# A mixture-of-experts encoder block on one core: where the loads of W2 stand in the queue of weight loads

## The chip, the cores and the metric

The kernel runs on one core of a Trainium2 chip. The metric is the time on the device in microseconds (us). Before the change three runs took 1417.34, 1419.44 and 1419.64 us; the median is 1419.44 us. One further execution was recorded by the profiler; all rows below are from it.

## The reference

One encoder layer over 512 tokens of width 1024, everything in float32:

- `n = RMSNorm(x)`, one projection, then two mixers side by side: dilated sliding-window attention over half of the columns, gated linear attention over the other half; `x = x + concat([a, g]) @ W_out`.
- A mixture of experts: `h = RMSNorm(x)`; a router chooses 4 of 32 experts for each token, with softmax gates over the four. For a token given to expert e, `hh = h @ w1[e] + b1[e]` (1024 to 2048 columns); the even columns are cut at 7, the odd ones to -7..7, `act = glu * sigmoid(1.702 * glu) * (lin + 1)`, `y = act @ w2[e] + b2[e]` (1024 to 1024). The four `y`, each times its gate, are added to the token's `x`.
- A last RMSNorm gives the output.

The weights of one expert are 8 MB of W1 and 4 MB of W2. All 32 experts are read, some 400 MB of the 454 MB that the kernel moves.

## The kernel before

Nothing is planned at run time except which expert a block takes. Each engine runs its own list of instructions in order, and lists wait for one another by semaphores. SP (SyncE) issues the weight loads, all on one hardware queue; GpSimd issues the gathers and scatters of token rows on its own software queue.

*Until the loop.* The mixers end in the output projection, four token tiles `t` of two halves `n` (names `("wo", t, n)`; TensorE, L711). For each tile the residual `x` is added, normed, scored by the router and ranked, so that a table says which tokens stand in which of 96 slots of each expert. SP stores each tile's normed rows `h` to `hn_d` (L435) and its `x` rows to `sum_d` (L436), each as ScalarE finishes `h`. GpSimd waits for the four stores of `h` (`s_hst`) and for the table (`s_tabr`, from VectorE's L1458), makes indices (L893) and gathers the rows of expert 0, and then of expert 1, from `hn_d` (L901, three DMAs each). VectorE turns gathered rows so that TensorE can use them (L1465, in `next_tokens`).

*The loop over blocks.* A block is one expert with its 96 slots; there are 32 here, and TensorE's loop runs two at a time (`q` = 0, 1). W1 has two buffers, `W1[0]` and `W1[1]`, each in four pieces (quarters `k` = 0 to 3, 2 MB, a semaphore each); W2 has one buffer in two halves (`f` = 0, 1, 2 MB each). TensorE's block is `hidden` (L804, W1) and then `product` (L811, W2). Hidden starts when the turned tokens are there (`s_xt`); product waits for each half of W2 (`s_w2[f]`). As TensorE is done with a piece it counts up `s_used`: four times in hidden, after product's group (2, 0) for half 0 and at the end for half 1. On SP, round b of the loop (L468 to L482) loads the b1 and b2 rows of expert b+1, then, each behind its `s_used`, the four pieces of W1 for expert b+2 (L459, into the buffer that block b uses) and the two halves of W2 for expert b+1 (L464). After 30 rounds the last W2 is loaded (L490 to L492).

On VectorE, block g ends with `next_tokens(g + 2)`: it waits for b1 of the next block (`s_b1`) and its gathered rows (`s_gath`), turns the rows (L1465), spreads b1, and only then adds b2 to the three parts of y (L1535), which ScalarE scales by the gates and GpSimd scatters with an add into `sum_d` (L963).

*The first loads of W1 and W2.* `W1[0]` and half of `W1[1]` are loaded during the output projection. The rest of `W1[1]` and all of W2 lie on memory that this stage still uses: W2 on `W_out`, quarter 3 of `W1[1]` on the mixers' output, both free when `("wo", 3, 1)` is done; quarter 2 on the router's operands, free when the table is done. L437 to L446 load them.

Of the kernel before, what the change touches and what calls it, by code (L numbers as in the profile page):

```python
# [17 lines left out]
NT, NK = SEQ // P, D // P  # L18
# [10 lines left out]
NF = FF // P  # L29
# [3 lines left out]
NG = SLOTS // GR  # L33
# [111 lines left out]
def encoder_block(nc, x, norm1_g, norm2_g, bg_f, bg_b, gla_g, w_in, rel_bias, wg_f, wg_b, w_out, router_w, router_b,  # L145
# [3 lines left out]
    def sem(name):  # L149
        return ctx.enter_context(nc.semaphore(name))  # L150
# [6 lines left out]
    def view(at, *shape, parts=P, dt=F32):  # L157
        n = int(np.prod(shape))
        assert at + n <= SIZE
        a = mem[0:parts, at:at + n]  # L160
        if dt is not F32:
            a = a.bitcast(dt)
        if len(shape) == 2:
            a = a.rearrange("p (a b) -> p a b", a=shape[0])
        if len(shape) == 3:
            a = a.rearrange("p (a b c) -> p a b c", a=shape[0], b=shape[1])
        if len(shape) == 4:
            a = a.rearrange("p (a b c d) -> p a b c d", a=shape[0], b=shape[1], c=shape[2])
        return a
# [3 lines left out]
    W2 = view(32768, NF, D)  # L173
# [138 lines left out]

    jobs = pre_jobs()
    index = {name: j for j, (name, _, _) in enumerate(jobs)}
    emptied, before = [], []
    count, last = {"v": 0, "a": 0}, {}
    for j, (_, e, b) in enumerate(jobs):
        count[e] += 1
        emptied.append(count[e])
        before.append(last.get(b))  # L320
        last[b] = j
# [6 lines left out]
    def wait_empty(eng, *names):  # L328

        most = {}  # L330
        for n in names:
            j = index[n]
            most[jobs[j][1]] = max(most.get(jobs[j][1], 0), emptied[j])
        for e, v in most.items():
            eng.wait_ge(bank_empty[e], v)

    def wait_full(eng, name):
        eng.wait_ge(bank_full, index[name] + 1)
# [28 lines left out]
    s_w2 = [sem(f"w2_half{f}_loaded") for f in range(2)]  # L367
    s_used = sem("weight_slot_used")
    s_idx, s_gath, s_yst = sem("indices_copied"), sem("tokens_gathered"), sem("y_added")
# [18 lines left out]
    @block.sync  # L388
    def _(sp):
        for t in range(NT):  # L390
            sp.dma_start(X[:, t, :], x[t * P:(t + 1) * P, :]).then_inc(s_x[t], 16)
        wv = w_in.rearrange("(k p) n -> p k n", p=P)

        def load_win(name, off, w=512):
            sp.dma_start(win[name], wv[:, :, off:off + w]).then_inc(s_win[name], 16)

        load_win("gqk", OFF_GQK)
        sp.dma_start(OH, const_rel).then_inc(s_oh, 16)
        load_win("gz", OFF_GZ, 32)
        load_win("aq", OFF_AQ)  # L400
        sp.dma_start(CF[:, P:NCF], const_f[:, P:NCF]).then_inc(s_const, 16)
        sp.dma_start(CIt, const_i).then_inc(s_const, 16)
        load_win("ak", OFF_AK)
        load_win("gv", OFF_GV)
        wait_full(sp, ("gqk", 3))
        load_win("av", OFF_AV)
        wait_full(sp, ("aq", 3))
        load_win("go", OFF_GO)


        wait_full(sp, ("o", NT - 1, 1))
        sp.dma_start(RWs, router_w.rearrange("(k p) e -> p k e", p=P)).then_inc(s_rw, 16)
        sp.dma_start(G2, bass.AP(norm2_g.tensor, 0, [[0, P], [1, D]])).then_inc(s_rw, 16)
        sp.dma_start(SEL.rearrange("p a b -> p (a b)"), const_late).then_inc(s_rw, 16)
        sp.dma_start(RB, bass.AP(router_b.tensor, 0, [[0, P], [1, E]])).then_inc(s_rw, 16)
        sp.dma_start(WO, w_out.rearrange("(k p) n -> p k n", p=P)).then_inc(s_wo, 16)

        def static_w1(q, k):
            sp.dma_start(W1[q][:, 2 * k:2 * k + 2, :],
                         w1[q].rearrange("(p k) n -> p k n", k=NK)[:, 2 * k:2 * k + 2, :]).then_inc(s_w1[q][k], 16)  # L420


        wait_full(sp, ("pv", NP - 1))
        for k in range(NK // 2):
            static_w1(0, k)
        static_w1(1, 0)
        wait_full(sp, ("gT", HG - 1))
        static_w1(1, 1)
        sp.wait_ge(s_tz, 16)
        sp.dma_start(B1Q[::GR, :], b1[0, :].rearrange("(j n) -> j n", j=NJ)).then_inc(s_b1, 16)  # L430
        sp.dma_start(B2Q[::GR, :], b2[0, :].rearrange("(j n) -> j n", j=NJ)).then_inc(s_b2, 16)
        rows = sum_d.ap().rearrange("(t p j) n -> t p (j n)", p=P, j=NJ)
        for t in range(NT):
            sp.wait_ge(s_hn, t + 1)
            sp.dma_start(hn_d[t * P:(t + 1) * P, :], HN[t % 2]).then_inc(s_hst[t], 16)  # L435
            sp.dma_start(rows[t], X[:, t, :]).then_inc(s_acc0, 16)  # L436
        wait_full(sp, ("wo", NT - 1, 1))  # L437
        for f in range(2):
            sp.dma_start(W2[:, 4 * f:4 * f + 4, :],
                         w2[0].rearrange("(p f) n -> p f n", f=NF)[:, 4 * f:4 * f + 4, :]).then_inc(s_w2[f], 16)  # L440

        sp.wait_ge(s_gath, 16 * NG)
        static_w1(1, 3)
        wait_empty(sp, ("rep",))
        sp.wait_ge(s_pay, NT)
        static_w1(1, 2)  # L446

        sp.wait_ge(s_emap, 1)
        sp.wait_ge(s_cmap, 1)
        pairs = sp.value_load(EMAP[0:1, N_PAIRS:N_PAIRS + 1], min_val=E // 2 - 1, max_val=E // 2 - 1 + HALF)  # L450

        def load_b1(e):
            sp.dma_start(B1Q[::GR, :], b1[bass.ds(e, 1), :].rearrange("e (j n) -> (e j) n", j=NJ)).then_inc(s_b1, 16)

        def load_b2(e):
            sp.dma_start(B2Q[::GR, :], b2[bass.ds(e, 1), :].rearrange("e (j n) -> (e j) n", j=NJ)).then_inc(s_b2, 16)

        def load_w1(q, k, e):
            sp.dma_start(W1[q][:, 2 * k:2 * k + 2, :],  # L459
                         w1[bass.ds(e, 1), :, :].rearrange("e (p k) n -> (e p) k n", k=NK)[:, 2 * k:2 * k + 2, :]  # L460
                         ).then_inc(s_w1[q][k], 16)

        def load_w2(f, e):
            sp.dma_start(W2[:, 4 * f:4 * f + 4, :],  # L464
                         w2[bass.ds(e, 1), :, :].rearrange("e (p f) n -> (e p) f n", f=NF)[:, 4 * f:4 * f + 4, :]
                         ).then_inc(s_w2[f], 16)

        with sp.Fori(0, pairs) as i:  # L468
            for q in range(2):
                e1 = sp.value_load(EMAP[0:1, bass.ds(2 * i + (q + 1), 1)], min_val=0, max_val=E - 1)  # L470
                sp.wait_ge(s_b1p, 2 * i + (q + 1))
                load_b1(e1)
                sp.wait_ge(s_b2p, 2 * i + (q + 1))
                load_b2(e1)
                e2 = sp.value_load(EMAP[0:1, bass.ds(2 * i + (q + 2), 1)], min_val=0, max_val=E - 1)
                for k in range(NK // 2):

                    sp.wait_ge(s_used, 2 * USES * i + (USES * q + k + 1))
                    load_w1(q, k, e2)
                for f in range(2):  # L480
                    sp.wait_ge(s_used, 2 * USES * i + (USES * q + NK // 2 + f + 1))
                    load_w2(f, e1)  # L482


        e1 = sp.value_load(EMAP[0:1, bass.ds(2 * pairs + 1, 1)], min_val=0, max_val=E - 1)
        sp.wait_ge(s_b1p, 2 * pairs + 1)
        load_b1(e1)
        sp.wait_ge(s_b2p, 2 * pairs + 1)
        load_b2(e1)
        for f in range(2):  # L490
            sp.wait_ge(s_used, 2 * USES * pairs + (NK // 2 + f + 1))
            load_w2(f, e1)  # L492
        sp.wait_ge(s_b1p, 2 * pairs + 2)
        sp.dma_start(B1Q[::GR, :], b1[0, :].rearrange("(j n) -> j n", j=NJ)).then_inc(s_b1, 16)
        sp.wait_ge(s_b2p, 2 * pairs + 2)
        sp.dma_start(B2Q[::GR, :], b2[0, :].rearrange("(j n) -> j n", j=NJ)).then_inc(s_b2, 16)
        sp.dma_start(FG, bass.AP(final_g.tensor, 0, [[0, P], [1, D]])).then_inc(s_fg, 16)
        sp.wait_ge(s_yst, 96 * pairs + 96)
        for t in range(NT):
            sp.dma_start(XF[:, t, :], rows[t]).then_inc(s_yl[t], 16)  # L500
        for t in range(NT):
            sp.wait_ge(s_fin, t + 1)
            sp.dma_start(out[t * P:(t + 1) * P, :], XF[:, t, :]).then_inc(s_out, 16)
        sp.wait_ge(s_out, 16 * NT)
# [1077 lines left out]
```

## Time and profile before

| | us |
|---|---|
| profiled execution, its own time | 1418.72 |
| its span, first to last instruction | 1416.9 |
| TensorE busy (matmuls) | 1338.5 (94%) |
| of it line 804 / line 811 | 666.9 / 341.6 |
| VectorE / ScalarE / GpSimd busy | 526.6 / 225.0 / 343.5 |
| chain that ended last: TensorE / DMA | 56% / 38% |

The last line is the one to begin with: the profile follows the work back from the last instruction, at each step to what released it. A high busy share of an engine says little by itself, as the stages have different limits. [...]

### The profile page before, as it was taken

What the parts mean: (1) busy time and instruction counts of PE and PEld (TensorE: products, weight loads), DVE (VectorE), ACT (ScalarE), POOL (GpSimd) and SP (SyncE); (2) the same over time, 40 slices, a digit from 0 to 9 for tenths busy, and PEclk for the clock granted to TensorE, in tenths of its full rate; (3) what the DMA queues carried; (4) which work ended last, traced back from release to release, by engine and by line L of the source; (5) the groups of instructions that cost most, each with busy time, mean ns of one, the idle gap of its engine ahead of it and who ended that gap; (6) DMA issues with size and microseconds to landing.
All of it is one profiled execution on the core that took longest, in us unless ns stands there. A gap on an engine that the chain in (4) does not pass through costs nothing.

```text
span 1416.9 us, 32951 instructions
## 1 busy us (share of the span) xinstructions
PE 1338.5 (94%) x13669; PEld 565.2 (40%) x13669; DVE 526.6 (37%) x1332; ACT 225.0 (16%) x452; POOL 343.5 (24%) x486
## 2 busy tenths in 40 slices
PE   6999989899699999999999999999999999999993
PEld 3444445555233433333334433333333443333331
DVE  2052443424434433333444333333443333333344
ACT  2052244424101011000000100000000000000002
POOL 2000000013522233322222333222222333322222
PEclk9999999999799999999999999999999999999997
DMA  9310000391799999999999999999999999999943
GB/s 320 111 63 0 27 27 1 143 384 62 306 380 417 416 420 416 417 411 414 413 416 417 417 415 416 413 412 412 413 414 414 415 413 412 411 404 412 367 152 127
DMA packets 62470, 454.04 MB, mean 320 GB/s; under 512 B 15443, under 2 KB 24471, under 8 KB 37868
## 3 DMA queue, kind: packets, MB, share of 16 engines
q1 hardware_dynamic: 41324, 432.31, 73.6%
q0 software_dynamic: 19760, 17.60, 5.8%
q10 hardware_dynamic: 1360, 3.78, 0.8%
q8 instruction: 17, 0.28, 0.1%
q14 instruction: 9, 0.07, 0.0%
HBM read 443.75 MB, written 19.05 MB: 327 GB/s over the span
## 4 chain that ended last, share of the span: by engine, by line
PE 56%; DMA 38%; DVE 2%; ACT 1%; issue 1%; POOL 1%; SPq 0%; DVEq 0%; POOLq 0%; ACTq 0%
DMA mem<-in_w 37%; PE bank L811 18%; PE bank L804 16%; PE bank L548 6%; PE bank L541 6%; PE bank L711 4%; PE bank L639 1%; PE bank L590 1%; ACT mem L976 1%; PE bank L678 1%; PE bank L685 1%; DMA mem<-in_x 1%; PE bank L725 0%; PE bank L664 0%; PE bank L612 0%
## 5 line engine op out<-in xcount | busy, mean ns | idle before, releaser
L804 PE MATMUL bank<-mem 128*32 128x512 f32 x6144 | 666.9, 593 | 9.5 <-DVE mem L1465 9.5
L804 PEld LDWEIGHTS bank<-mem 128*32 128x32 f32 x6144 | 195.5, 110 | 461.4 <-issue 455.9
L811 PE MATMUL bank<-mem 128*32 128x256 f32 x6144 | 341.6, 379 | 20.4 <-DMA mem<-in_w 20.4
L811 PEld LDWEIGHTS bank<-mem 128*32 128x32 f32 x6144 | 193.4, 110 | 176.5 <-DMA mem<-in_w 36.5
L1511 DVE TENSOR_TENSOR mem<-bank,mem 128x512 f32<-128x512 f32 x96 | 63.7, 663 | 460.1 <-PE bank L804 460.1
L963 POOL DMA_INDIRECT sum_d<-mem x96 | 152.9, 1592 | 18.4 <-issue 18.4
L1147 ACT ACTIVATE mem<-mem 128x256 f32<-128x256 f32 x96 | 43.3, 451 | 665.6 <-DVE mem L1512 665.6
L951 POOL COPY mem<-mem 128x3 f32 x32 | 5.8, 180 | 566.7 <-issue 566.7
L901 POOL DMA_INDIRECT mem<-hn_d,mem x102 | 106.1, 1040 | 32.5 <-issue 32.4
L1153 ACT ACTIVATE mem<-mem 128x256 f32<-128x256 f32 x96 | 48.8, 508 | 275.2 <-DVE mem L1535 264.5
L1535 DVE TENSOR_TENSOR mem<-bank,mem 128x256 f32<-128x256 f32 x96 | 40.3, 420 | 123.2 <-PE bank L811 123.2
L548 PE MATMUL bank<-mem 128*128 128x512 f32 x192 | 85.6, 599 | 0.0
L541 PE MATMUL bank<-mem 128*128 128x512 f32 x192 | 83.3, 593 | 1.5 <-ACT mem L1001 1.5
L1465 DVE STREAM_TRANSPOSE mem<-mem 128x256 f32<-128x256 f32 x99 | 56.5, 622 | 31.6 <-DMA mem<-in_b 25.6
L910 POOL TENSOR_TENSOR mem<-mem 128x512 f32<-128x512 f32 x8 | 10.1, 1267 | 230.5 <-DVE mem L1365 230.5
L1521 DVE STREAM_TRANSPOSE mem<-mem 128x256 f32<-128x256 f32 x96 | 62.8, 654 | 3.3
L877 POOL TENSOR_TENSOR mem<-mem 128x1 f32<-128x1 f32 x134 | 61.7, 461 | 3.4
L711 PE MATMUL bank<-mem 128*128 128x512 f32 x128 | 58.0, 598 | 1.2 <-ACT mem L976 1.2
L541 PEld LDWEIGHTS bank<-mem 128*128 128x128 f32 x192 | 36.2, 190 | 48.0 <-issue 47.2
L548 PEld LDWEIGHTS bank<-mem 128*128 128x128 f32 x192 | 35.5, 190 | 46.7 <-issue 45.5
L1515 DVE SCALAR_TENSOR_TENSOR mem<-mem 128x256 f32<-128x256 f32 x96 | 41.0, 427 | 12.0
L976 ACT ACTIVATE mem<-bank 128x512 f32<-128x512 f32 x52 | 28.6, 599 | 99.2 <-PE bank L541 58.2
(202 smaller groups left out, 682.9 us busy)
## 6 DMA issues: line engine op xcount, KB each, us to landing
mem<-in_w SPq DMA_DIRECT2D x192, 2048.0 KB, 23.1
mem<-in_w_in SPq DMA_DIRECT2D x6, 2048.0 KB, 13.7
mem<-in_w_out SPq DMA_DIRECT2D x1, 4096.0 KB, 15.6
mem<-rel_d ACTq DMA_DIRECT2D x8, 448.0 KB, 5.5
mem<-in_x SPq DMA_DIRECT2D x4, 512.0 KB, 5.8
hn_d<-mem SPq DMA_DIRECT2D x4, 512.0 KB, 3.3
sum_d<-mem SPq DMA_DIRECT2D x4, 512.0 KB, 4.4
mem<-sum_d SPq DMA_DIRECT2D x4, 512.0 KB, 5.5
```

The lines of the kernel that those rows point to most:

```text
L541: m = pe.matmul(b[:, :], w[:, k, c * P:(c + 1) * P], NTt[:, k, :], start=k == 0, stop=k == NK - 1)
L548: m = pe.matmul(b[:, :], NTt[:, k, t * P:(t + 1) * P], w[:, k, :], start=k == 0, stop=k == NK - 1)
L711: m = pe.matmul(b[:, :], MIX[:, k, t * P:(t + 1) * P], WO[:, k, n * 512:(n + 1) * 512], start=k == 0, stop=k == NK - 1)
L804: m = pe.matmul(bank[r][GR * j:GR * (j + 1), :], XT[:, r, k, :], W1[q][:, k, 512 * j:512 * (j + 1)], start=k == 0, stop=k == NK - 1)
L811: m = pe.matmul(bank[3 + r][GR * j:GR * (j + 1), 0:256], ATT[:, r, 2 * f2 + c, :], W2[:, 2 * f2 + c, 256 * j:256 * (j + 1)], start=f2 == 0 ...
L877: pool.tensor_tensor(held[:, 2 + n:3 + n], held[:, 0:1], held[:, 1:2], ALU.add)
L901: pool.indirect_dma_start(out=XG[:, r, :], out_offset=None, in_=quarters, in_offset=bass.IndirectOffsetOnAxis(GI[:, r:r + 1], 0), bounds_c ...
L963: pool.indirect_dma_start(out=sum_d.ap(), out_offset=bass.IndirectOffsetOnAxis(SI[:, r:r + 1], 0), in_=YN[:, r, :], in_offset=None, bounds ...
L1153: act.activation(YN[:, r, :], YB[:, r, :], ACT.Copy, scale=GTC[:, r:r + 1]).then_inc(s_yn, 1)
L1465: v.transpose(XT[:, r, :, :], XG[:, r, :].rearrange("p (i k) -> p k i", k=NK)).then_inc(s_xt, 1)
L1511: step(v.tensor_tensor(z, bank[r][:, :], B1T, ALU.add))
L1521: v.transpose(ATT[:, r, :, :], ACTV[:, r, :].rearrange("p (i f) -> p f i", f=NF)).then_inc(s_at, 1)
```

## The change

Two edits on SP's list. In the loop, the loads of W2 for expert b+1 stand between the second and the third quarter of W1 for expert b+2; the last two quarters no longer wait for `s_used` of their own, as the waits for W2 come later in TensorE's order. Before the loop, half 0 of the first W2 is issued as soon as `("wo", 3, 1)` is done, ahead of the last tile's stores; half 1 and quarter 3 of `W1[1]` follow the stores; quarter 3 no longer waits for the first gather (`s_gath`). Quarter 2 keeps its waits.

```diff
--- before.py
+++ after.py
@@ -430,17 +430,21 @@
         sp.dma_start(B1Q[::GR, :], b1[0, :].rearrange("(j n) -> j n", j=NJ)).then_inc(s_b1, 16)
         sp.dma_start(B2Q[::GR, :], b2[0, :].rearrange("(j n) -> j n", j=NJ)).then_inc(s_b2, 16)
         rows = sum_d.ap().rearrange("(t p j) n -> t p (j n)", p=P, j=NJ)
-        for t in range(NT):
+
+        def static_w2(f):
+            sp.dma_start(W2[:, 4 * f:4 * f + 4, :],
+                         w2[0].rearrange("(p f) n -> p f n", f=NF)[:, 4 * f:4 * f + 4, :]).then_inc(s_w2[f], 16)
+
+        for t in range(NT):
+            if t == NT - 1:
+                wait_full(sp, ("wo", NT - 1, 1))
+                static_w2(0)
             sp.wait_ge(s_hn, t + 1)
             sp.dma_start(hn_d[t * P:(t + 1) * P, :], HN[t % 2]).then_inc(s_hst[t], 16)
             sp.dma_start(rows[t], X[:, t, :]).then_inc(s_acc0, 16)
-        wait_full(sp, ("wo", NT - 1, 1))
-        for f in range(2):
-            sp.dma_start(W2[:, 4 * f:4 * f + 4, :],
-                         w2[0].rearrange("(p f) n -> p f n", f=NF)[:, 4 * f:4 * f + 4, :]).then_inc(s_w2[f], 16)
-
-        sp.wait_ge(s_gath, 16 * NG)
+        static_w2(1)
         static_w1(1, 3)
+
         wait_empty(sp, ("rep",))
         sp.wait_ge(s_pay, NT)
         static_w1(1, 2)
@@ -473,13 +477,16 @@
                 sp.wait_ge(s_b2p, 2 * i + (q + 1))
                 load_b2(e1)
                 e2 = sp.value_load(EMAP[0:1, bass.ds(2 * i + (q + 2), 1)], min_val=0, max_val=E - 1)
-                for k in range(NK // 2):
-
+
+
+                for k in range(NK // 4):
                     sp.wait_ge(s_used, 2 * USES * i + (USES * q + k + 1))
                     load_w1(q, k, e2)
                 for f in range(2):
                     sp.wait_ge(s_used, 2 * USES * i + (USES * q + NK // 2 + f + 1))
                     load_w2(f, e1)
+                for k in range(NK // 4, NK // 2):
+                    load_w1(q, k, e2)
 
 
         e1 = sp.value_load(EMAP[0:1, bass.ds(2 * pairs + 1, 1)], min_val=0, max_val=E - 1)
```

## Rows read from the trace of the kernel before

**Rows 1.** Chain that ended last, in order of time: start, us, what.
```profile
375.40 22.77 PE bank L804 x192
...
656.20 20.60 PE bank L804 x192
676.80 10.41 PE bank L811 x192
687.37 24.61 DMA mem<-in_w
712.02 7.16 PE bank L811 x128
...
1354.94 7.11 PE bank L811 x128
1362.06 15.49 PE bank L804 x144
```
**Rows 2.** Waits: engine line <- releaser: us in total, times, longest us.
```profile
DVE mem L1465 <- DMA mem<-in_b: 25.6, 21, 1.7
...
PE bank L811 <- DMA mem<-in_w: 20.4, 21, 1.4
```
**Rows 3.** Windows: PE, PEld, DVE, ACT, POOL busy; clock; DMA share, GB/s.
```profile
712.00:1340.00 628.00, 609.80 (x7524) 242.58 (x7528) 230.83 (x562) 56.25 (x117) 184.72 (x258) 1.00 1.02 413
```
**Rows 4.** Timeline of SP: start, us of the issue, engine, line, transfer.
```profile
357.52 0.32 SPq L435 DMA_DIRECT2D hn_d<-mem  x1
...
373.51 0.80 SPq L419 DMA_DIRECT2D mem<-in_w  x2
...
386.07 0.36 SPq L459 DMA_DIRECT2D mem<-in_w  x1
388.07 0.34 SPq L459 DMA_DIRECT2D mem<-in_w  x1
...
405.28 0.34 SPq L464 DMA_DIRECT2D mem<-in_w  x1
408.73 0.33 SPq L464 DMA_DIRECT2D mem<-in_w  x1
```
**Rows 5.** Issue to landing of the loads issued at 386.07, 388.07 and 408.73.
```profile
DMA to landing us min/median/max: 8.7/8.7/8.7
...
DMA to landing us min/median/max: 15.3/15.3/15.3
...
DMA to landing us min/median/max: 16.2/16.2/16.2
```
**Rows 6.** Timeline of VectorE in block 10; in brackets its wait before.
```profile
712.28 1.72 DVE L1465 STREAM_TRANSPOSE mem<-mem 128x256 f32<-128x256 f32 x3 [1.05 <-DMA mem<-in_b]
```
**Rows 7.** Timeline between the output projection and the loop, TensorE, GpSimd, VectorE.
```profile
351.92 1.94 PE L711 MATMUL bank<-mem 128*128 128x512 f32 x4
...
366.36 0.21 POOL L893 TENSOR_TENSOR mem<-mem 128x3 int32<-128x3 int32 x1 [4.48 <-DVE mem L1458]
...
373.59 1.67 DVE L1465 STREAM_TRANSPOSE mem<-mem 128x256 f32<-128x256 f32 x3 [5.98 <-DMA mem<-hn_d,mem]
```
**Rows 8.** DMA queues (packets, MB, share): 371 to 373, 375 to 380, 380 to 386.
```profile
q0 software_dynamic: 144, 0.27, 37.3%
q1 hardware_dynamic: 25, 0.15, 17.9%
...
q1 hardware_dynamic: 118, 1.90, 89.7%
...
q0 software_dynamic: 229, 0.25, 12.4%
```
**Rows 9.** Issue to landing: L435 first tile, L435 last tile, L963 in all.
```profile
DMA to landing us min/median/max: 15.5/15.5/15.5
...
DMA to landing us min/median/max: 2.7/2.7/2.7
...
DMA to landing us min/median/max: 3.7/15.5/19.9
```

## The prediction

> **What bounds the kernel now.** I read the chain of waits first. Behind the first gather it holds only TensorE and the weight loads. Block 0 (one expert) starts at 375.40 us; block 9 still ends on TensorE alone (676.80 + 10.41); from block 10 on each block hands over to a load: the wait that began at 687.37 ends at 711.98, and the last at 1354.94, after which 7.11 us of products lead straight to block 31 at 1362.06 [rows 1]. From there to the span's end, 1416.9, are 54.8 us with no weight load in the chain. The table of waits names the late piece: TensorE waits at line 811 (second product) 21 times for a weight load, in sum 20.4 us, and VectorE waits as often for the b1 row before the next tokens are turned [rows 2]. The DMA engines are full in that stretch, share 1.02 [rows 3].
>
> So the loop has two paces. W2's second half for block b (call it f1(b); the first f0(b); the W1 quarters of block b are k0(b) to k3(b)) landed for block 1 at 408.73 + 16.2 = 424.9 [rows 4, 5] and for block 30 at 1354.94 [rows 1]: 930.0 / 29 = 32.07 us a block, six loads of 5.35. TensorE alone needs 20.60 + 10.41 = 31.0 (the chain's unstalled lines [rows 1]). The reader is to see that the end is set by when a continuous stream of loads began, what is in it up to the last load that somebody waits for, and how much work follows that load. TensorE has 1.1 us a block to spare.
>
> **The change part by part.** *Loop order.* Before, the queue holds k0, k1, k2, k3(b+2), f0, f1(b+1); after, k0, k1(b+2), f0, f1(b+1), k2, k3(b+2). Same bytes; no instruction is added. Three things follow.
>
> First, the head. f0(1) may not be issued before block 0 has used f0(0): 405.28 in the trace [rows 4]. Before, the queue had k2(2), k3(2) to move till then. After, it holds nothing: k1(2) landed at 388.07 + 15.3 = 403.4 [rows 4, 5], and the stream restarts with f0(1). A load into an empty queue takes 8.7 us from issue to landing (k0(2) [rows 5]), so f0(1) lands at 414.0; f1(1), k2(2), k3(2) follow at 5.4 each ((424.9 - 403.4) / 4), the last at 430.1. Before, these same four loads were through at 424.9. The stream is 5.2 us late. Bounds: 1.9 if the restart costs nothing beyond 5.4; 8.4 if the first load meets what k1(2) met (it landed 8.6 behind k0(2), 3.2 over 5.4). I take 5.2, whose row is the same kind of load in the same place. Afterwards the stream stays fed: f0(2) becomes issuable 31 us after f0(1), about 436.3, and the queue wants it at 430.1 + 2 x 5.4 = 440.9, less the 3.3 us (8.7 - 5.4) from issue to first data; the margin grows 1.1 us a block.
>
> Second, who is waited for. SP issues b1(g+1) at the head of its next round, so it stands behind everything issued before it. Today that is f1(g); VectorE's turn of the next tokens starts 0.26 us after TensorE's wait for f1 ends (712.28 against 712.02 [rows 6, 1]). After, k2 and k3(g+1) stand in between, and VectorE's code waits for b1 before the turns. W2's wait goes (f1 now lands two loads, 10.7 us, earlier against the rest), and what is late next is b1: block g+1 starts 0.26 + 1.72 + 0.1 = 2.1 us after k3(g+1), instead of 7.1 us after f1(g). Behind the waiting turn on VectorE stand the b1 spread and the three additions of b2, and behind those ScalarE's gate scaling and GpSimd's scatter; they slip by up to 5 us into a block in which nobody needs them before its own products, some 20 us on. On SP, k2 and k3(b+2) now stand behind W2's two waits; they land 2 us before their block starts, and hidden asks for k2 only half-way, 10 us later. The loads ahead of block 31 are the same set both times (all but f0, f1(31)), so this saves 7.1 - 2.1 = 5.0.
>
> Third, the rate of 32.07 is kept: 5.2 late, 5.0 saved, block 31 at +0.2.
>
> *Issue around the last tile.* W1[1]'s third and fourth quarters go out up to 14 us sooner (373.51 before [rows 4]), which buys nothing: block 1 needs them 33 us into the loop, and the stream's restart hangs on block 0. f0(0) is issued when the last output product ends, 351.92 + 1.94 = 353.86 [rows 7], ahead of the last tile's store of h (357.52 [rows 4]) on one queue. By 8.7 it lands at 362.6; the store then takes its 2.7 [rows 9], 365.3, and GpSimd needs it only when the token table is ready, 366.36 [rows 7]. Cost nothing, cover 1.1 us; each us that the load takes longer is a us on the gather. The first tile's store shows that this queue does hold a store back: 15.5 us behind six loads [rows 9].
>
> Then the gather itself: its indices are made at 366.36, its data turned from 373.59 [rows 7], and that starts block 0. Before, the loads ran out just then: in 371 to 373 GpSimd's queue moved its 144 packets [rows 8]. After, f1(0), k3(1) and, as soon as the late entries are counted, k2(1) are queued: 362.6 plus the two stores plus three loads of 5.4 is past 379. The nearest row is the second gather, the same bytes with loads beside it: 375 to 380 lists SP's queue alone, though it was issued; 229 packets (the overflow entries among them) lie in 380 to 386 [rows 8], six us instead of two. I take **4.0** and call it d. Bounds: -1 (the first gather too met the tail of a load) to 15.5 - 3.7 = 11.8, what loads do to GpSimd's scatter in the loop [rows 9]. All of d is paid: TensorE idles until the gather is turned, block 0 shifts, and with it 405.28 and the stream. [...]
>
> **Sum.** +5.2 - 5.0 + 4.0 = +4.2. The profiled execution took 1418.72 us (span 1416.9), 0.7 below the median 1419.44; against its own time 1418.7 + 4.2 = **1422.9 us**, +0.3%.
>
> **Rivals.**
> (A) *The gather is hidden anyway*, d near 0: its packets are small and the loads may not hold them. Then +0.2: 1418.9, no change. For it: 25 packets of the loads shared the first gather's stretch [rows 8] and it still took two us. Against: the second gather's six us, the scatter's 15.5 [rows 8, 9].
> (B) *Faster.* Two forms. The stream of loads gets quicker: it ran at 31.90 a block from 424.9 to 711.98, and at 32.15 from there to 1354.94; without the W2 stall, 20 blocks at 0.25 would give back 5.0, so 1417.9 with d = 4 and 1413.9 with d = 0. Or b1 isn't held behind k2 and k3, W2 stays the last wait, and the start is 7.1 us after an f1(30) that lands 10.7 earlier: +5.2 - 10.7 + 4.0 = -1.5, 1417.2, with d = 0 1413.2. Against the second: b1's wait follows f1's by 0.26 us, 21 times. [...]
> (C) *Clearly slower*: f0(0) holds up the store of h and so the gather's issue. If the store lands as late as tile 0's, 357.52 + 15.5 = 373.0, that is 6.7 past 366.36, and with d = 4 the total is 1429.6. It decides from 1.1 us of delay on.
> (D) *The order doesn't do what it says*: line 811 keeps its 21 waits. That is B's second form, at 1417.2.
>
> **Chances.** Forecast 0.50 (of it 0.38 above +2.8 us, 0.12 below), A 0.23 (all but 0.03 no change), B 0.15 (both forms pass -2.8 only with d below some 2.5; that part alone is counted here: 0.14 faster, with larger d they lie in A), C 0.12. 0.2%, what a measurement of this kernel can tell from no change, is 2.8 us. Faster 0.14, within 0.2% 0.33, slower 0.53. The range: 1416.5 leaves out B's far ends, 1428.0 most of C.
>
> **What would show it.** Start of line 804 near 379.4, VectorE's wait for the first gather 4 us longer; no wait of line 811 for a load; instead line 804 waiting about 24 times, 1.1 us each, from about block 8 (7.3 us of slack at block 2 over 1.1), for the turn at line 1465, and that line waiting for b1 some 6 us a block; a hole in the DMA before the first W2 issue at line 464. Wrong if line 811 still waits, if block 0 starts by 376, or if block 31 starts before 1361.

## The result, and the profile after

The changed kernel took 1424.24 us in the median of 6 runs (1422.23 to 1425.48), the kernel before 1417.91 beside it: ratio 1.0045, 95% interval 1.0034 to 1.0056, that is 6.4 us slower (4.8 to 7.9). In a second series it was 1.0045 again (1.0031 to 1.0059). Its profiled execution is the quickest of the first six, 1422.23 us with a span of 1420.5, so the traces below show 3.6 us of the loss and the runs show more.

The transition, in the timeline of SP of the kernel after (start, us of the issue; L435 is W2's half, L443 and L444 the last tile's stores, L419 W1's quarters, L463 and L468 the loop's W1 and W2, L457 b1):

```profile
353.07 0.33 SPq L435 DMA_DIRECT2D mem<-in_w  x1
356.71 0.32 SPq L443 DMA_DIRECT2D hn_d<-mem  x1
...
357.55 0.49 SPq L435 DMA_DIRECT2D mem<-in_w  x1
358.08 9.14 SPq L419 DMA_DIRECT2D mem<-in_w  x2
...
389.75 1.69 SPq L463 DMA_DIRECT2D mem<-in_w  x2
408.33 4.21 SPq L468 DMA_DIRECT2D mem<-in_w  x2
412.74 0.85 SPq L463 DMA_DIRECT2D mem<-in_w  x2
414.43 0.60 SPq L457 DMA_DIRECT2D mem<-in_b  x1
```

GpSimd's index instruction and TensorE's first matmul of block 0 in the same trace (in brackets the wait before it):

```profile
365.55 0.21 POOL L900 TENSOR_TENSOR mem<-mem 128x3 int32<-128x3 int32 x1 [4.48 <-DVE mem L1465]
...
379.08 22.11 PE L811 MATMUL bank<-mem 128*32 128x512 f32 x192 [13.98 <-DVE mem L1472]
```

From index to block 0 it is 13.5 us; before it was 375.40 - 366.36 = 9.0 [rows 1, 7]. SP's queue now moves loads right through the gather. DMA queues of the kernel after in 369 to 378 us (packets, MB, share):

```profile
q1 hardware_dynamic: 234, 3.56, 94.1%
q0 software_dynamic: 144, 0.27, 8.0%
```

The same 144 packets of GpSimd's queue took two us beside 25 packets before [rows 8].

The waits of the kernel after (us in total, times, longest), which answer to [rows 2]:

```profile
DVE mem L1472 <- DMA mem<-in_b: 142.4, 26, 6.6
...
PE bank L811 <- DVE mem L1472: 35.1, 22, 14.0
...
DVE mem L1472 <- DMA mem<-hn_d,mem: 10.5, 1, 10.5
```

The second product (now L818) waits for no load any more. In its place hidden (L811) waits for the turned tokens, 14.0 us once for the first gather and 21 times about 1.0, and the turn waits for b1, 5.5 us a time. The chain's last two blocks (start, us, what; compare [rows 1]):

```profile
1301.49 20.81 PE bank L811 x192
1322.29 10.40 PE bank L818 x192
...
1335.31 28.69 DMA mem<-in_b
1364.11 0.21 DVE mem L1472
...
1365.85 15.70 PE bank L811 x144
```

b1's row of 8 KB is 28.69 us under way behind the weight loads issued before it; it lands at 1364.00, and block 31 starts 1.85 us later. From block 0 to block 31 it is 1365.85 - 379.08 = 986.8 us, and before 1362.06 - 375.40 = 986.7 [rows 1]. So in this trace the loop's new order has traded one wait for another at the same pace, and what was lost lies ahead of block 0.

### The profile page after: what moved, and what is told of

Its sections match the earlier page's. It is cut to its first block, busy times and chain, and to the rows that moved or that the text cites. A ratio compares the mean times of both kernels' runs of the same rounds, so it can differ in the third digit from the quotient of the medians.

```text
span 1420.5 us, 32891 instructions
## 1 busy us (share of the span) xinstructions
PE 1338.0 (94%) x13669; PEld 571.8 (40%) x13669; DVE 521.9 (37%) x1332; ACT 219.8 (15%) x452; POOL 343.6 (24%) x486
## 4 chain that ended last, share of the span: by engine, by line
PE 67%; DMA 24%; DVE 3%; issue 2%; SPq 2%; ACT 1%; POOL 1%; DVEq 0%; POOLq 0%; ACTq 0%
PE bank L811 30%; DMA mem<-in_b 22%; PE bank L818 15%; PE bank L555 6%; PE bank L548 6%; PE bank L718 4%; DVE mem L1472 1%; PE bank L646 1%; PE bank L597 1%; ACT mem L983 1%; PE bank L685 1%; PE bank L692 1%; SPq L463 1%; DMA mem<-hn_d,mem 1%; PE bank L732 0%
## 5 line engine op out<-in xcount | busy, mean ns | idle before, releaser
L811 PE MATMUL bank<-mem 128*32 128x512 f32 x6144 | 666.9, 593 | 35.1 <-DVE mem L1472 35.1
L811 PEld LDWEIGHTS bank<-mem 128*32 128x32 f32 x6144 | 196.7, 110 | 489.8 <-issue 471.6
L818 PE MATMUL bank<-mem 128*32 128x256 f32 x6144 | 337.4, 379 | 0.0
L818 PEld LDWEIGHTS bank<-mem 128*32 128x32 f32 x6144 | 198.8, 110 | 146.4 <-issue 19.2
L1154 ACT ACTIVATE mem<-mem 128x256 f32<-128x256 f32 x96 | 43.2, 450 | 646.7 <-DVE mem L1519 646.7
L1160 ACT ACTIVATE mem<-mem 128x256 f32<-128x256 f32 x96 | 43.6, 501 | 304.1 <-DVE mem L1542 294.1
L1542 DVE TENSOR_TENSOR mem<-bank,mem 128x256 f32<-128x256 f32 x96 | 35.9, 413 | 30.5 <-PE bank L818 30.5
```

Of the source, the lines that this page charges most:

```text
L811: m = pe.matmul(bank[r][GR * j:GR * (j + 1), :], XT[:, r, k, :], W1[q][:, k, 512 * j:512 * (j + 1)], start=k == 0, stop=k == NK - 1)
L818: m = pe.matmul(bank[3 + r][GR * j:GR * (j + 1), 0:256], ATT[:, r, 2 * f2 + c, :], W2[:, 2 * f2 + c, 256 * j:256 * (j + 1)], start=f2 == 0 ...
L1160: act.activation(YN[:, r, :], YB[:, r, :], ACT.Copy, scale=GTC[:, r:r + 1]).then_inc(s_yn, 1)
```

## The experiments

Theory: the early W1 quarters beside the first gather cost some 4.5 us; the loop's order costs nothing net, as b1 takes the place of W2. Rival: the loop's order is the loss, or the end is set by the sum of the loads whatever stands where. Each ratio is to the kernel before, run on the same chip; 1417 us times it gives the us.

**1. The loop's order alone** (loads ahead of the loop as before).

```diff
-                for k in range(NK // 2):
+                for k in range(NK // 4):
                     sp.wait_ge(s_used, 2 * USES * i + (USES * q + k + 1))
                     load_w1(q, k, e2)
...
+                for k in range(NK // 4, NK // 2):
+                    load_w1(q, k, e2)
```

> The loop's new order alone, the loads ahead of the loop as before. Theory (all of the loss is the first gather among loads): +0.2 us against the kernel before, within -2 to +2; block 0 starts where it did, 375.4 or so; no wait of the second product for a load, some 22 waits of the first product for the turned tokens; block 31 starts 986 to 988 us after block 0. Rival (the new order in the loop is the loss): +4 to +6 with block 0 unmoved, block 31 starting 990 us or more after block 0.

Measured: 1418.56 us, ratio 1.0010 (1.0001 to 1.0019), +1.4 us. Its waits, and the start of block 31 in its chain:

```profile
DVE mem L1466 <- DMA mem<-in_b: 142.6, 26, 6.5
...
PE bank L805 <- DVE mem L1466: 30.4, 22, 9.4
```
```profile
1362.25 15.70 PE bank L805 x144
```

Block 0 starts at 375.04, so it is 987.2 us between the two blocks and no wait of the product. The theory holds, though not at its centre of +0.2: a small loss of 0.1 to 2.7, not the 4 to 6 of the rival.

**2. The early issue alone** (the loop's order as before; the edit is the change's first half).

> The early issue alone, the loop's order as before. Theory: block 0 starts 4 to 4.5 us later behind GpSimd's index instruction than before, the loop's stream of loads starts that much later, the second product keeps its 20 or so waits, the whole kernel is 4 us slower (+3 to +6). Rival (loop order is the loss, or the pieces that are issued early pay the gather back): within 1 us of the kernel before, or faster.

Measured: 1421.72 us, ratio 1.0033 (1.0021 to 1.0045), +4.7. The index, block 0, the product's waits and block 31 in its trace:

```profile
366.02 0.21 POOL L899 TENSOR_TENSOR mem<-mem 128x3 int32<-128x3 int32 x1 [4.48 <-DVE mem L1464]
...
379.68 22.34 PE L810 MATMUL bank<-mem 128*32 128x512 f32 x192 [14.10 <-DVE mem L1471]
```
```profile
PE bank L817 <- DMA mem<-in_w: 19.8, 21, 1.5
```
```profile
1365.36 15.49 PE bank L810 x144
```

Block 0 starts 379.68 - 366.02 = 13.7 us after the index, the product keeps its 21 waits, and block 31 starts 985.7 us after block 0. 1.4 + 4.7 makes 6.1 of the 6.4 of both. Most of the loss is this half.

**3. and 4. b1 and b2 ahead of the late quarters of W1**, in the changed kernel and in the loop's order alone. The first block's rows are loaded ahead of the loop, and the loads at the head of each round go.

```diff
-                sp.wait_ge(s_b1p, 2 * i + (q + 1))
-                load_b1(e1)
-                sp.wait_ge(s_b2p, 2 * i + (q + 1))
-                load_b2(e1)
...
                 for f in range(2):
                     sp.wait_ge(s_used, 2 * USES * i + (USES * q + NK // 2 + f + 1))
                     load_w2(f, e1)
+                sp.wait_ge(s_b1p, 2 * i + (q + 2))
+                load_b1(e2)
+                sp.wait_ge(s_b2p, 2 * i + (q + 2))
+                load_b2(e2)
                 for k in range(NK // 4, NK // 2):
                     load_w1(q, k, e2)
```

> The changed kernel with the b1 and b2 rows of a block issued ahead of the third and fourth quarter of its W1, nothing else. Theory (b1 behind two quarters of W1 is the last wait): the wait for b1 shrinks to under 2 us a block, the second product waits for W2 again some 20 times, block 31 starts 5.5 us earlier than in the changed kernel, so about 1 us faster than the kernel before (-2.5 to +1). Rival (the first product's wait has another cause, as the gathered rows or the DMA engines' pace): no change against the changed kernel, +4 to +6.

> The loop's new order with b1 and b2 ahead of the third and fourth quarter, and the loads ahead of the loop as before. Theory: 5.2 us late at the head, 10.7 less in front of the last load that is waited for, no loss at the gather: 5.5 us faster than the kernel before (-3.5 to -7), faster than both. Rival (what sets the end is the sum of the loads, wherever b1 stands): 0 to +1 us.

Measured: 1417.30 us, 1.0003 (0.9994 to 1.0012), and 1412.64 us, 0.9970 (0.9959 to 0.9981). Against the same kernel without the edit (1.0045 and 1.0010) that is 5.9 and 5.7 us, where 5.5 was expected. The waits of the first of the two:

```profile
DVE mem L1473 <- DMA mem<-in_b: 21.9, 17, 2.2
...
PE bank L819 <- DMA mem<-in_w: 17.2, 17, 1.6
```

The product waits for W2 again, 17 times, and the turn waits for b1 only 1.3 us a time. Where b1 stands in the queue decides which wait is last.

**5. W1 behind the gather again**, W2's halves left around the last tile's stores.

```diff
         static_w2(1)
+        sp.wait_ge(s_gath, 16 * NG)
         static_w1(1, 3)
```

> The changed kernel, with the wait for the first gather put back in front of the third quarter of the second W1 (and so of the fourth); W2's halves stay around the last tile's stores. Theory (the W1 quarters run beside the gather; W2 is through by then, landed at about 369.5 while the gather's packets begin near 370): block 0 starts 8.5 to 9.1 us after GpSimd's index instruction instead of 13.5, the kernel is 1 to 1.5 us slower than the one before, as with the loop's order alone. Rival (it is W2's early halves and the stores behind them that hold the gather): 13.5 us stay, +6.

Measured: 1416.27 us, 0.9997 (0.9988 to 1.0006). Index and block 0 in its timeline:

```profile
365.51 0.21 POOL L901 TENSOR_TENSOR mem<-mem 128x3 int32<-128x3 int32 x1 [4.47 <-DVE mem L1466]
...
373.19 23.37 PE L812 MATMUL bank<-mem 128*32 128x512 f32 x192 [8.12 <-DVE mem L1473]
```

7.7 us, which is 5.8 less than in the changed kernel and 1.3 less than before the change. So W1's quarters hold the gather, and W2's early halves help it: half 1 landed at 357.55 + 11.9 = 369.5 in the trace after, where before it landed at 359.2 + 13.8 = 373.0 and was still running when the gather began. I had expected 8.5 to 9.1 us here and a kernel 1 to 1.5 us slower than the one before; it is 0.4 faster (1.7 faster to 0.9 slower). The gather alone is quicker than I knew. The DMA queues of this kernel in 368 to 371 us, then those of the changed kernel in 370 to 377:

```profile
q0 software_dynamic: 144, 0.27, 30.8%
...
q1 hardware_dynamic: 6, 0.02, 1.4%
...
q1 hardware_dynamic: 177, 2.64, 90.3%
q0 software_dynamic: 144, 0.27, 10.3%
```

The 144 packets take three us with the loads out of the way and some seven beside them. The two us of [rows 8] are not the gather's own time: before, its first issue was at 367.10 and its packets came only from 371 on, as W2's half ran out.

**6. to 8. The first round in the old order**, so that the queue has no hole while block 0 runs; then with b1 first; then with W2's early halves too (W1 behind the gather).

```diff
+        weights_round(None, 0, 0, NK // 2)
+        weights_round(None, 1, 1, NK // 4)
+        with sp.Fori(0, pairs - 1) as i:
+            at_half[0] = i
+            weights_round(2 * i, 2, 0, NK // 4)
+            weights_round(2 * i, 3, 1, NK // 4)
```

(`weights_round(at, c, q, n)` is the loop's body for block at + c, with n quarters of W1 ahead of W2.)

> The loop's new order, but not in the first round, which keeps the old order (all four quarters of W1, then W2), so that the queue has no hole while block 0 runs; loads ahead of the loop as before, b1 and b2 where they were. Theory (the hole at the head costs 5.2): the time from block 0 to block 31, 987.2 us with the new order alone, falls to 982 (981.5 to 984), the kernel is 3.5 to 5 us faster than the one before. Rival (the first round's order is indifferent, 987 is the pace of the loads): 986.5 to 987.5, within 1.5 us of the one before.

> As the last one, and b1 and b2 issued ahead of the late two quarters of W1. Theory (the two prices add up): block 0 to block 31 in 976 to 979 us, 7.5 to 10 us faster than the kernel before. The queue may run dry for 2 to 3 us before the second block's W2 may be issued, which is the difference from the full 10.5. Rival (one bound takes over from the other): 981 to 982, as with b1 first alone, -4.5.

> As peel_b1_first, with W2's first halves issued around the last tile's stores as in the changed kernel, and the W1 quarters behind the gather. Theory: W2 lands some 3.5 us sooner, the gather loses its last neighbour and block 0 starts up to 0.6 us sooner after the index instruction; 0 to -0.6 against peel_b1_first. Rival (the store of h, now behind half of W2, comes late for the gather): +1 or more.

Measured: 1417.42 us, 1.0005 (0.9996 to 1.0014); 1411.97, 0.9966 (0.9954 to 0.9978); 1409.97, 0.9953 (0.9939 to 0.9966). The theory of the first two fell: from block 0 to 31 the trace of the first has 1359.64 - 373.16 = 986.5 us, the rival's number, and the second 980.8 (1354.17 - 373.39) against 981.6 without the edit. Windows of the first around its W2 loads for block 2, the first of them issued at 433.81 (the columns are those of [rows 3]):

```profile
425.00:431.00 6.00, 6.00 (x100) 2.96 (x96) 5.55 (x14) 0.90 (x2) 0.00 (x0) 1.00 0.90 369
431.00:434.80 3.80, 3.80 (x80) 2.17 (x72) 1.75 (x5) 0.51 (x1) 0.69 (x4) 1.00 0.10 26
434.80:445.00 10.20, 10.20 (x120) 3.50 (x116) 1.37 (x5) 1.02 (x2) 8.58 (x10) 1.00 0.99 399
```

The hole has moved by a block: the queue is nearly dry for 3.8 us because the next half of W2 may not be issued before block 1 has used the last. I take it that W2's release, one per block at TensorE's pace, bounds the stream from the front whatever round one does; that is read from this window and was not tested by itself. What the first round's order is worth shows in three pairs of kernels that differ in nothing else (6 and 1, 7 and 4, 8 and 9). From block 0's second product to block 31 it is 0.7, 0.7 and 0.4 us in their traces, and by the runs 0.7, 0.6 and 1.7, none of them clear of the intervals. That is little of the 5.2. The third is 1.8 us quicker than the second; its interval doesn't part them, its trace does at the gather (7.7 us from index to block 0 against 9.3).

**9. The two causes taken out**: edits 3 and 5 together. **10. The changed kernel again.**

> The changed kernel with both causes taken out: W1's last two quarters behind the first gather again, b1 and b2 ahead of the late quarters of W1 in every round. Theory (the prices add up: -1.3 for W2's early halves, +1.4 for the order in the loop, -5.7 for b1): block 0 starts 7.7 us after the index instruction, block 31 some 981.6 after block 0, 5 to 6.5 us faster than the kernel before, the same as with the first round in the old order (-6.4), as that round's hole only moves to the next block. Rival (the first round's order was worth something after all): 1.5 us or more slower than that, -3.5 to -5.

> The changed kernel once more, beside the kernels it is compared with. Theory: the sum of its two parts measured alone, +1.4 and +4.6: +6.0 (+4.8 to +7). Rival (the parts don't add up, one hides the other): +4.6 or less.

Measured: 1411.78 us, 0.9965 (0.9953 to 0.9977), 5.0 faster than the kernel before; and 1422.92, 1.0045 (1.0031 to 1.0059), 11.3 us between them. Block 0 comes 7.6 us after the index, block 31 982.2 later. Whether the first round's order is worth the 1.7 that separates it from number 8 stays open: the intervals overlap, and the traces differ by 0.6.

**11. Without b1 and b2 in the loop; 12. the rows on sixteen partitions.**

```diff
-            sp.dma_start(B1Q[::GR, :], b1[bass.ds(e, 1), :].rearrange("e (j n) -> (e j) n", j=NJ)).then_inc(s_b1, 16)
+            sp.dma_start(B1Q[::8, 0:128], b1[bass.ds(e, 1), :].rearrange("e (j n) -> (e j) n", j=16)).then_inc(s_b1, 16)
...
+            for i in range(4):
+                ins = v.stream_shuffle(dst[:, w * i:w * (i + 1)], src[:, 0:w], [8 * i] * GR)
```

> As best, without the loads of b1 and b2 in the loop (expert 0's rows are used for all experts, so its output isn't the block's). [...]

> As best, but the rows of b1 and b2 lie on sixteen partitions instead of four (512 and 256 bytes each instead of 2048 and 1024), spread by four short shuffles each on VectorE instead of one. [...] VectorE's extra shuffles, under 1 us a block, have slack.

Measured: 1406.17 us, 0.9925 (0.9911 to 0.9938), and 1410.56 us, 0.9949 (0.9936 to 0.9963). Without the rows the kernel is 5.7 us faster than number 9 by the runs, and still behind W2. Its block 0 in the timeline, its last blocks in the chain, and its wait for W2:

```profile
373.44 22.15 PE L800 MATMUL bank<-mem 128*32 128x512 f32 x192 [8.09 <-DVE mem L1462]
```
```profile
1343.23 7.11 PE bank L807 x128
1350.35 15.49 PE bank L800 x144
```
```profile
PE bank L807 <- DMA mem<-in_w: 12.5, 15, 1.3
```

Block 0's second product in the chain of number 11 and of number 9, and number 9's block 31:

```profile
395.58 10.36 PE bank L807 x192
...
396.95 10.36 PE bank L820 x192
...
1355.75 15.49 PE bank L813 x144
```

Block 31 starts 976.9 us after block 0, 5.3 sooner than in number 9. Of that 1.25 is block 0's first product (22.15 us against 23.40), which differs from trace to trace; behind it 954.8 us are left against 958.8, 4.0 fewer. I had put it at within 1 us of number 9, by the bytes, or else at 5 us or more, and the second is right in the total: 12 KB a block, 0.1% of the bytes, cost the kernel 5.7 us by the runs. In the loop the trace puts it at 0.13 us a block. The edit also takes SP's issues and waits for the rows away, and no run parts these from the transfers. On sixteen partitions some 2 us seem to come back (2.3 by the runs, 1.8 in the trace from block 0's second product), less than the 3 to 5 that I had guessed and more than none, the other guess; the intervals of 9 and 12 overlap, so this isn't settled, nor is what the rest is. Through which DMA engines the rows go is in no view here.

## Why the prediction was right, step by step

The time is in the range, the direction is right, the size 4.2 against 6.4.

- **The head.** Predicted: the loop's stream restarts with f0(1) and k3(2) lands at 430.1. In the loop's order alone, where block 0 starts 0.4 earlier, that load is issued at 409.8 and lands 20.2 later, at 430.0. The hole stands in the windows of the kernel after:

```profile
389.00:406.00 17.00, 17.00 (x212) 6.26 (x208) 9.19 (x21) 1.34 (x3) 2.31 (x4) 1.00 0.81 277
406.00:410.00 4.00, 4.00 (x80) 2.31 (x76) 1.36 (x5) 0.51 (x1) 0.72 (x4) 1.00 0.27 57
```

- **Who is waited for.** Predicted: no wait of the product, some 24 waits of hidden of 1.1 us behind b1; measured 21 of 1.0 beside the first. Moving b1 alone gave the 5.5 us, twice (5.9, 5.7). The pace forecast with it, block 31 at +0.2 against block 0, was +0.1 in the trace after, but the runs of the loop's order alone say 1.4 (0.1 to 2.7). The start of block 0 is an unsteady mark: after its wait for the gather TensorE runs the first microseconds at a granted clock of 0.50 and the rest of the block at 1.00, and block 0's first product (hidden) lasts 22.1 us in the trace after and 22.8 before, against 20.60 in block 9 [rows 1]. The first stretch and one behind it in the trace before, then the start of block 0's second product before and after:

```profile
375.40:379.00 3.60, 3.60 (x20) 0.98 (x24) 3.53 (x7) 0.00 (x0) 2.77 (x5) 0.50 1.00 423
380.00:385.00 5.00, 5.00 (x52) 1.43 (x48) 1.21 (x7) 0.00 (x0) 3.90 (x6) 1.00 1.04 433
```
```profile
398.16 10.36 PE bank L811 x192
...
401.20 10.36 PE bank L818 x192
```

Counted from there, block 31 comes after 963.9 us before and 963.3 in number 2, which have the old order; in the four traces with the new one (the kernel after, numbers 1, 5 and 10) it comes after 964.6 to 964.9. So about 1 us of the loop's 1.4 is in the traces too, and no step of the forecast has it: 5.2 - 5.0 = 0.2 was a us too small. Number 6, with the first round in the old order, has 963.9 again, which points to the head. Of the 2.2 us by which the forecast fell short (6.4 against 4.2) this is the larger part.

- **The store of h.** Predicted to cost nothing, with 1.1 us of cover. The landing of f0(0) isn't on record in the trace after, where its 128 packets lie between 353.07 and 360 us; the same load took 8.0 and 8.1 us in the traces of numbers 9 and 12, not 8.7. The store landed 6.3 us after 356.71, at 363.0, which is 2.5 us before GpSimd's 365.55. Rival C did not occur.
- **The gather, d.** Predicted 4.0; the trace after has 4.5, the early issue alone 4.7 in the runs. It is a sum of two: -1.3 because W2's first halves are out of the gather's way sooner, which I had put at no more than -1 and then left out, and +5.8 for W1's quarters beside it (13.5 against 7.7). Neither stands in the prediction's sum, so that 4.0 came within 0.7 is in part luck. Counted to block 0's second product the two are -0.8 and +4.6 in the same traces (31.8 us after the index before, 31.05 in number 5, 35.65 after). In 370 to 377 us SP's queue moved 177 packets beside the gather's 144; in what order the packets of the two went is in no view here.
- **The rest.** 1.4 and 4.7 make 6.1 of the 6.4. Rival A (gather hidden) fell with number 2. Of rival B the second form fell with numbers 3 and 4; the first, a quicker stream without the W2 stall, too: the pace stayed.

One step failed when it was carried on: I took the 5.2 us of the hole for a price of the first round's order, and numbers 6 and 7 show that only some 0.7 of it is to be had there. The hole comes back a block later, where W2's one buffer isn't free yet.

## What to carry to other kernels

On SP's queue a transfer's place was its deadline (b1's 8 KB were 28.69 us under way behind the weight loads): before a big load is moved, look which small one is issued behind it and who waits for that, and move the small one first (5.7 us here for 12 KB). W1's early quarters bought nothing here, as the queue could not be kept full later (DMA share 0.27 in 406 to 410 us), and they were paid for by the small transfer beside them (5.8 us on a gather of 0.27 MB); hold back those that nobody needs yet (W1 here), send those whose memory is free long before (W2). Where a buffer is single, look at when it is released: here filling the hole ahead of that only moved the hole.

## What the runs showed of the hardware that was not expected

The rows of b1 and b2, two transfers of 8 and 4 KB a block through four partitions, made the kernel 5.7 us faster when they were left out, 4.0 of it in the trace behind block 0's first product, 0.13 a block. That is far over their bytes: at the 413 GB/s of the loop [rows 3] 12 KB are 0.03 us. The gather of 144 packets was through by 371 us with the loads out of the way, 4.7 us after its first issue at 366.25 (number 5), and by 377 beside a full queue of weight loads, 10.7 us after 366.29 (the kernel after), though it is issued on another queue. Its first packet came some 4 us after the issue instead of 2, and the packets then took about twice as long.
